# Dilated bias rows spread in SBUF and stored whole, bias tables loaded in the second even stage, and the samples' feed-forward state rows handled in the prompt's stage

## The diff under test

The dilated rows are built in SBUF: ScalarE writes each exponential a second time, with the dilation as its step, into a zeroed tile `dil`, and one DMA stores the tile as all of `LD`. The four stores of zeros and the four strided stores go. The loads of the tables move from the place between the first and the second even stage to a place in the second, behind its load for EO0. GpSimd issues the first 8 casts before it writes zeros, and zeroes `tp11` later. The samples' state rows are loaded, transposed and copied during the down projection of the prompt stage before (P3, ffn), in two halves of 2816 columns at partitions 0 and 64; the new state rows are stored in two halves as well.

```diff
...
         return order[:n]
+
+    def coming(self, n):
+        return [self.ring[(self.turn + i) % len(self.ring)] for i in range(n)]
 
...
     B.tp = [None if t[0] == "n" else K.buf("tp%d" % i, [128, 512]) for i, t in enumerate(TABLES)]
+    K2 = Arena(nc, keys, mark)
+    B.dil = K2.buf("dil", [4, 4, 1024])
     B.wst, B.near = K.buf("wst", [128, 4, 128]), K.buf("near", [8, 3, 4, 8])
...
     B.act = A.buf("ffn_P_act", [128, 22, 512], BF16)
+    turned = A.pos
     B.up = [A.buf("ffn_P_up%d" % i, [128, 2, 514]) for i in range(2)]
...
     A.pos = mark + 4096
-    B.act, B.hs = A.buf("ffn_S_act", [128, 22, 128], BF16), A.buf("ffn_S_hs", [128, 44, 32])
+    B.act = A.buf("ffn_S_act", [128, 22, 128], BF16)
     A.pos = free
...
     B.c0t = [A.buf("ffn_S_c0t%d" % i, [128, 2, 128]) for i in range(3)]
-    at = A.pos
-    B.stg = A.buf("ffn_S_stg", [32, 5632])
-    A.pos = at
-    B.ost = A.buf("ffn_S_ost", [32, 5632])
+    A.pos = turned
+    B.stg = A.buf("ffn_S_stg", [96, 2816])
+    A.pos = turned
+    B.ost, B.hs = A.buf("ffn_S_ost", [96, 2816]), A.buf("ffn_S_hs", [128, 44, 32])
 
...
         sp.e.dma_start(out=N.LU[g], in_=B.zt[:, 0:640]).then_inc(*lu.up(("zu", g), 16))
-    for g in range(4):
-        sp.e.dma_start(out=N.LD[g], in_=B.zt[:, 0:1024]).then_inc(*lu.up(("zd", g), 16))
-    sp.wait_ge(lu, ("zd", 3))
+    sp.wait_ge(lu, ("zu", 2))
     for g in range(3):
...
         sp.e.dma_start(out=N.LU[g, :, 128:257], in_=B.ebv[0:4, g, :]).then_inc(*lu.up(("u", g), 16))
-        nj = 129 if g < 2 else 33
-        ldv = N.LD[g]
-        sp.e.dma_start(out=bass.AP(ldv.tensor, ldv.offset + 8, [[1024, 4], [DIL[g], nj]]), in_=B.ebv[0:4, g, 0:nj],
-                       allow_slow_non_contiguous=True).then_inc(*lu.up(("d", g), 16))
-    ldv = N.LD[3]
-    sp.e.dma_start(out=bass.AP(ldv.tensor, ldv.offset + 128, [[1024, 4], [4, 129]]), in_=B.ebv[0:4, 2, :],
-                   allow_slow_non_contiguous=True).then_inc(*lu.up(("d", 3), 16))
+    sp.e.dma_start(out=N.LD.rearrange("t h x -> h t x"), in_=B.dil[0:4, :, :]).then_inc(*lu.up("d", 16))
 
...
     B, lu = N.par, N["st_lu"]
-    sp.wait_ge(lu, ("d", 3))
+    sp.wait_ge(lu, "d")
     for ti, t in enumerate(TABLES):
...
     pool.e.memset(B.zt[:], 0.0).then_inc(*up("zt"))
-    for ti, t in enumerate(TABLES):
-        if t[0] == "c":
-            pool.e.memset(B.tp[ti][:], 0.0).then_inc(*up(("tp", ti)))
+    pool.e.memset(B.dil[:], 0.0).then_inc(*up("dil"))
 
...
     B, up = N.par, N["pool_par"].up
+    pool.wait_ge(N["st_lu"], "d")
+    pool.e.memset(B.tp[11][:], 0.0).then_inc(*up(("tp", 11)))
     pool.wait_ge(N["ld_late"], "all")
...
 
+DILATED = {0: [(0, 8, 1, 129)], 1: [(1, 8, 4, 129)], 2: [(2, 8, 16, 33), (3, 128, 4, 129)]}
+
+
 def act_params(N, act):
+
     B = N.par
+    act.wait_ge(N["pool_par"], "dil")
     for g in range(3):
...
         act.wait_ge(N["pe_par"], key)
-        act.e.activation(out=B.ebv[0:4, g, :], in_=N.bank(key)[0:4, 0:129], func=AF.Exp).then_inc(*N.frees(key, "act_par", key))
+        ps = N.bank(key)
+        for t, at, step, nj in DILATED[g]:
+            act.e.activation(out=tok(B.dil[0:4, t, at:at + 1], 0, [[step, nj]]), in_=ps[0:4, 0:nj], func=AF.Exp)
+        act.e.activation(out=B.ebv[0:4, g, :], in_=ps[0:4, 0:129], func=AF.Exp).then_inc(*N.frees(key, "act_par", key))
 
...
         load_x(N, sp, "P", 1, range(2, 4))
+    if (kind, g) == GROUPS[1]:
+        sp_tables(N, sp)
     sp_load_w(N, sp, WNUM[place, "EO1"])
...
         sp_load_w(N, sp, WNUM[place, "U%d_%d" % (l, b)])
-        if kind == "S" and b == 0:
-            wait_border(N, sp, place)
-            sp.e.dma_start(out=B.stg[:], in_=dr["sffn"][l].rearrange("i r c -> (i r) c")).then_inc(*N["ld_sffn"].up(l, 16))
     for o in range(8):
         sp_load_w(N, sp, WNUM[place, "D%d_%d" % (l, o)])
+        if before_s_ffn(place) and o == 4:
+            sp.wait_ge(N["dve_ffn"], ("act", kind, g, l, 21))
+            sp.wait_ge(N["pool_ffn"], ("halo", kind, g, l, 21))
+            src = dr["sffn"][l].rearrange("i r c -> (i r) c")
+            for q in range(2):
+                sp.e.dma_start(out=N.ff["S"].stg[64 * q:64 * q + 32, :], in_=src[:, DFF * q:DFF * q + DFF]).then_inc(
+                    *N["ld_sffn"].up(l if q else (l, q), 16))
         if kind == "S" and o == 1:
-            sp.wait_ge(N["dve_ffn"], ("ost", l, 40))
-            sp.e.dma_start(out=dr["s_ffn"][l].rearrange("i r c -> (i r) c"), in_=B.ost[:]).then_inc(*N["st_sffn"].up(l, 16))
+            sp.wait_ge(N["dve_ffn"], ("ost", l, 42))
+            dst = dr["s_ffn"][l].rearrange("i r c -> (i r) c")
+            for q in range(2):
+                sp.e.dma_start(out=dst[:, DFF * q:DFF * q + DFF], in_=B.ost[64 * q:64 * q + 32, :]).then_inc(
+                    *N["st_sffn"].up(l if q else (l, q), 16))
     if kind == "P" and g == 3:
...
                 for gv in range(2):
-                    pool.wait_ge(N["dve_ffn"], ("hs", l, 16 * ((gv * 22 + j) // 16)))
+                    pool.wait_ge(N["dve_ffn"], ("hs", l, 22 * gv + 16 * (j // 16)))
                     ins = pool.e.tensor_copy(out=u[:, gv, :, 0:2], in_=B.hs[:, gv * 22 + j, :].rearrange("p (i r) -> p i r", r=2))
...
         N.wfree[i] = ("pe_ffn", key)
+
+
+def before_s_ffn(place):
+    return place[2] == "ffn" and place[0] == "P" and stage_after(place) == ("S", 0, "ffn", place[3])
+
+
+OST_PARTS = [(22 * q + c, min(4, 22 - c)) for q in range(2) for c in range(0, 22, 4)]
+HS_PARTS = ((0, 16), (16, 6), (22, 16), (38, 6))
+
+
+def pe_sample_rows(N, pe, l):
+
+    B = N.ff["S"]
+    pe.wait_ge(N["ld_sffn"], l)
+    for (c0, n), bank in zip(HS_PARTS, N.coming(len(HS_PARTS))):
+        key = ("hs", l, c0)
+        ps, freed = N.claim(key, bank)
+        pe_wait_bank(pe, N, freed)
+        for i in range(n):
+            q, c = (c0 + i) // 22, (c0 + i) % 22
+            s = slice(64 * q, 64 * q + 32)
+            mm = pe.e.transpose(out=ps[:, i * 32:(i + 1) * 32], in_=B.stg[s, c * 128:(c + 1) * 128], identity=N.ident[s, s])
+        mm.then_inc(*N["pe_ffn"].up(key))
 
...
         pe_io(N, pe, place, b)
-        if kind == "S" and b == 0:
-            pe.wait_ge(N["ld_sffn"], l)
-            for c0 in range(0, 44, 16):
-                n = min(16, 44 - c0)
-                key = ("hs", l, c0)
-                ps, freed = N.claim(key)
-                pe_wait_bank(pe, N, freed)
-                for i in range(n):
-                    c = c0 + i
-                    mm = pe.e.transpose(out=ps[:, i * 32:(i + 1) * 32], in_=B.stg[0:32, c * 128:(c + 1) * 128], identity=N.ident[0:32, 0:32])
-                mm.then_inc(*up(key))
     pe_down(N, pe, place, 0, range(21))
...
         pe.wait_ge(N["pool_ffn"], ("halo", kind, g, l, 21))
-        for c0 in range(0, 44, 4):
+        for c0, n in OST_PARTS:
             key = ("ost", l, c0)
...
             pe_wait_bank(pe, N, freed)
-            for i in range(4):
+            for i in range(n):
                 mm = pe.e.transpose(out=ps[0:32, i * 128:(i + 1) * 128], in_=B.ho[:, c0 + i, :, :].rearrange("p i r -> p (i r)"), identity=N.ident[:])
...
         pe_down(N, pe, place, o, range(22))
+        if before_s_ffn(place) and o == 5:
+            pe_sample_rows(N, pe, l)
         pe_sum_y(N, pe, place, o - 2)
...
     dve_border(N, dve, stage_before(place))
-    if kind == "S":
-        for c0 in range(0, 44, 16):
-            n = min(16, 44 - c0)
-            key = ("hs", l, c0)
-            dve.wait_ge(N["pe_ffn"], key)
-            dve.e.tensor_copy(out=B.hs[:, c0:c0 + n, :], in_=N.bank(key)[:, 0:n * 32].rearrange("p (c r) -> p c r", r=32)).then_inc(*N.frees(key, "dve_ffn", key))
     prow = 4 * l
...
     if kind == "S":
-        for c0 in range(0, 44, 4):
-            key = ("ost", l, c0)
+        for c0, n in OST_PARTS:
+            key, s, c = ("ost", l, c0), slice(64 * (c0 // 22), 64 * (c0 // 22) + 32), 128 * (c0 % 22)
             dve.wait_ge(N["pe_ffn"], key)
-            dve.e.tensor_copy(out=B.ost[:, c0 * 128:(c0 + 4) * 128], in_=N.bank(key)[0:32, 0:512]).then_inc(*N.frees(key, "dve_ffn", key))
+            dve.e.tensor_copy(out=B.ost[s, c:c + 128 * n], in_=N.bank(key)[0:32, 0:128 * n]).then_inc(*N.frees(key, "dve_ffn", key))
     dve_ahead(N, dve, place)
+    if before_s_ffn(place):
+        dve.wait_ge(N["pool_ffn"], ("halo", kind, g, l, 21))
+        for c0, n in HS_PARTS:
+            key = ("hs", l, c0)
+            dve.wait_ge(N["pe_ffn"], key)
+            dve.e.tensor_copy(out=N.ff["S"].hs[:, c0:c0 + n, :], in_=N.bank(key)[:, 0:n * 32].rearrange("p (c r) -> p c r", r=32)).then_inc(
+                *N.frees(key, "dve_ffn", key))
 
...
             sp_ffn(N, sp, kind, g, l)
-        if (kind, g, what) == ("P", 0, "even"):
-            sp_tables(N, sp)
     sp_copy_piece(N, sp, len(COPY_PIECES))
...
     pool_params(N, pool)
+    pool_cast(N, pool, 8)
     pool_table_zeros(N, pool)
```

## What the kernel has to compute

```python
C_PATTERNS = ((128, 1), (512, 4), (2048, 16))       # (window, dilation) of three groups

def odd_mixer(h, kv_bufs, w_in, rel_bias, ...):
    ...
    for g, (window, dilation) in enumerate(C_PATTERNS):
        ...
        J = window // dilation + 1
        bias = rel_bias[t5_bucket(dilation * jnp.arange(J)), g * C_HEADS:(g + 1) * C_HEADS]
        o_g, lse_g = dilated_attn(q[:, :, g], kv_full, offset, window, dilation, bias)

def dilated_attn(q, kv_full, offset, window, dilation, bias):
    # a query attends to keys at distances 0, d, 2d, ..., window
    ...
    s = jnp.einsum('bqhd,bqjhd->bqhj', qb, kv_sel[:, :, :, 0]) + bias_hj[None, None]

def conv_ffn(h, buf, w_up, dw_w, dw_b, w_down):
    up = h @ w_up                                    # 1024 -> 2 * 2816
    c, buf_new = causal_dwconv(up, buf, dw_w, dw_b)  # 3 taps; buf: the last 2 rows of up
    g, val = jnp.split(c, 2, axis=-1)
    return (jax.nn.gelu(g) * val) @ w_down, buf_new

def trunk(x, ...):
    for layer in range(2):                           # layer 0: even_mixer, layer 1: odd_mixer
        x = x + rmsnorm(mixer(rmsnorm(x)))
        x = x + rmsnorm(conv_ffn(rmsnorm(x), ffn_buf[layer]))
```

## Where the time went without the edit

| | before |
|---|---|
| time, median of 3 runs | 3030.12 us (3021.83 to 3065.43) |
| the profiled execution's own time | 3020.57 us |
| its span, slowest core | 3019.0 us (cores 2997.6 to 3019.0) |
| granted TensorE clock, mean of the cores | 0.773 to 0.779 of full speed |
| busy: TensorE, VectorE, ScalarE, GpSimd | 69%, 57%, 44%, 13% of the span |
| chain of waits, share: TensorE, VectorE, "issue", DMA, ScalarE, SyncE's queue | 31%, 26%, 16%, 15%, 5%, 4% |
| SyncE issues the table loads | 242.88 to 297.70 us |
| TensorE's table matmuls | from 425.57 us |
| E3's matmuls end in the second even stage (the last slot is free) | 344.37 us |
| the sample feed-forward stages' loads of the state rows start | 1988.86 and 2924.13 us |
| DMA share of the core's 16 engines, 1978 to 1989, 1989 to 2000, 2000 to 2010 us | 0.39, 0.74, 0.60 |
| the same, 2010 to 2050 and 2050 to 2090 us | 0.97, 0.95 |

### Profiler output for the unedited kernel

How to read it: one execution, slowest core, us unless ns; L and a number is a source line. 1 busy time by engine, 2 the same in 40 slices (tenths; PEclk the granted TensorE clock), 3 DMA queues, 4 the chain that set the end, 5 groups by cost and what they waited for, 6 DMA issues and landing times.

```text
span 3019.0 us, 41609 instructions; the slowest of 8 cores (2997.6 to 3019.0 us)
## 1 busy us (share of the span) xinstructions
PE 2086.2 (69%) x12721; PEld 1133.3 (38%) x12721; DVE 1707.2 (57%) x2929; ACT 1326.5 (44%) x2679; POOL 384.4 (13%) x702
## 2 busy tenths in 40 slices
PE   4424449897585888975643599867585567799875
PEld 2211214343342334432212244345353357644445
DVE  1854586593334757496966786652434422285924
ACT  2233146574333656535341575542333311174824
POOL 2000202321000112000000021120000022220302
PEclk9657659999775989976766699877685655599977
DMA  9999984799991557641215348578231476664435
GB/s 156 173 92 98 166 94 148 144 226 188 180 157 62 181 158 225 202 161 49 98 45 159 126 167 250 148 224 229 98 120 52 139 258 248 248 208 152 140 121 204
DMA packets 192926, 474.74 MB, mean 157 GB/s; under 512 B 62683, under 2 KB 133641, under 8 KB 166575
## 3 DMA queue, kind: packets, MB, share of 16 engines
q1 hardware_dynamic: 77639, 402.05, 43.8%
q0 software_dynamic: 112048, 64.53, 18.7%
q10 hardware_dynamic: 3024, 5.51, 0.5%
HBM read 501.31 MB, written 156.33 MB: 218 GB/s over the span
## 4 chain that ended last, share of the span: by engine, by line
PE 31%; DVE 26%; issue 16%; DMA 15%; ACT 5%; SPq 4%; POOL 1%; DVEq 1%; another core or an unknown queue 1%; ACTq 0%; POOLq 0%
PE ps L1694 9%; DVE ffn_P_c0t L1822 7%; PE ps L1103 7%; DMA wslot<-wsc 6%; DMA od_S_cst<-c 4%; DVE ffn_P_act L1831 3%; DVE ev_P_cc L1499 3%; PE ps L1121 3%; DMA wsc<-w_in_even 2%; DVE yT_P L1058 2%; DMA p_kv<-od_P_kvs 2%; PE ps L2118 1%; PE ps L2067 1%; DVE od_P_pT L2302 1%; DVE hT L1022 1%
## 5 line engine op out<-in xcount | busy, mean ns | idle before, releaser
L1103 PE MATMUL ps<-hT,wslot 128*128 128x512 bf16 (+1 forms) x4760 | 919.8, 356 | 63.0 <-DMA wslot<-wsc 26.0
L1103 PEld LDWEIGHTS ps<-hT,wslot 128*128 128x128 bf16 x4760 | 443.7, 102 | 525.2 <-issue 91.5
L1694 PE MATMUL ps<-ffn_P_act,wslot 128*128 128x512 bf16 x1408 | 337.1, 396 | 72.6 <-DVE ffn_P_act L1831 67.3
L1499 DVE SCALAR_TENSOR_TENSOR ev_P_cc<-ev_P_ub,cbp,ev_P_cc 128x512 f32<-128x512 f32 x480 | 326.0, 744 | 0.5
L1776 ACT ACTIVATE ffn_P_c0t<-ps,ffnp 128x512 f32<-128x512 f32 x352 | 277.5, 788 | 90.0 <-DVE ffn_P_act L1831 90.0
L1058 DVE TENSOR_TENSOR yT_P<-yT_P,rstd_post 128x512 f32<-128x512 f32 x128 | 86.8, 688 | 384.9 <-ACT rstd_post L1008 384.9
L1825 DVE SCALAR_TENSOR_TENSOR ffn_P_c0t<-ffn_P_up,ffnp,ffn_P_c0t 128x512 f32<-128x512 f32 x352 | 264.4, 751 | 38.0 <-DVE ffn_P_c0t L1822 1.8
L1822 DVE SCALAR_TENSOR_TENSOR ffn_P_c0t<-ffn_P_up,ffnp,ffn_P_c0t 128x512 f32<-128x512 f32 x352 | 262.4, 745 | 3.6 <-ACT ffn_P_c0t L1776 3.6
L1694 PEld LDWEIGHTS ps<-ffn_P_act,wslot 128*128 128x128 bf16 x1408 | 141.6, 101 | 260.0 <-issue 109.5
L1773 ACT COPY ffn_P_up<-ps 128x512 f32<-128x512 f32 x352 | 206.8, 587 | 7.8 <-PE ps L1103 7.8
L1132 ACT COPY yT_P<-ps 128x512 f32<-128x512 f32 x128 | 74.9, 585 | 251.4 <-PE ps L1694 166.1
(11 more groups left out here) (331 smaller groups left out, 2850.8 us busy)
## 6 DMA issues: line engine op xcount, KB each, us to landing
wslot<-wsc SPq DMA_DIRECT2D x165, 1024.0 KB, 7.2
s_kv<-c SPq DMA_DIRECT2D x128, 510.0 KB, 7.8
wslot<-wsc SPq DMA_DIRECT2D x80, 704.0 KB, 6.4
od_S_cst<-c SPq DMA_DIRECT2D x16, 2048.0 KB, 9.6
wsc<-w_up POOLq DMA_DIRECT2D x44, 512.0 KB, 121.7
od_S_cst<-c SPq DMA_DIRECT2D x16, 1024.0 KB, 6.4
s_kv<-c SPq DMA_DIRECT2D x32, 504.0 KB, 13.4
wslot<-wsc SPq DMA_DIRECT2D x25, 512.0 KB, 8.5
```

What stands on the lines that cost most here:

```text
L1103: mm = pe.e.matmul(ps[0:M, 0:T], lhsT=w[:, k, col0:col0 + M], rhs=N.hT[:, k, 0:T], start=(k == 0), stop=(k == 7))
L1499: ins = dve.e.scalar_tensor_tensor(out=cc, in0=uj, scalar=N.cbp[:, c, j:j + 1], in1=cc, op0=ALU.mult, op1=ALU.add)
L1694: mm = pe.e.matmul(N.down[o][:, 0:T], lhsT=w[:, j, :], rhs=B.act[:, j, :], start=(j == 0), stop=(j == 21))
```

## Forecast, written ahead of the run

Bounds: the activations' load in the first even stage, a weight load in the second, weight loads at almost full DMA in the sample feed-forward. 10 + 30 - 3 + 10 = 47 us, from 3030 to 2983 us, between 2955 and 3015.

## Measured

The edit saved 1.4% of the run time.

The changed kernel takes 2979.18 us (median of 4 runs, 2972.41 to 2983.54); the kernel before, run beside it, 3025.97 us. The ratio is 0.9856, with a 95% interval of 0.9817 to 0.9894. A second comparison on another chip, in five rounds, gave 0.9802 (0.9756 to 0.9848). In some executions of either kernel the cores of one or both dies run at a lower granted clock and take longer; every ratio here is taken without these, so this one is not 2979.18 over 3025.97, where one such execution of 3065.43 us is counted in. The profiled execution's span is 2977.2 us on the slowest core (2943.3 to 2977.2), 3019.0 before.

What follows compares the result with a forecast made beforehand.

Steps and rivals of the forecast that it cites:

- The strided stores: End of the first even stage: without the four-byte pieces, about a third of 32 us goes, 10 us saved.
- The moved table loads: Second even stage: the weight load goes out near 271 us and lands near 290, not 321.00: 30 us saved.
- The new wait for tables: Second even stage, before the table matmuls: some 80 us against 55 us of issuing, a possible short wait, 3 us lost.
- The samples' rows: Two sample feed-forward stages: about 12 us of idle DMA time back, prompt stage takes transposes; net 5 us each, 10 us.
- The way to the other side: Second even stage: tables land late under casts, hold TensorE 60 us, nothing else saved; about 3050 us; chance of slower 0.04.

## Looking back

### Why the prediction was right, and where its steps missed

The forecast was 2983 us, in 2955 to 3015, within 2% of before; measured were 2979.18 us and 1.4% less. The sum of 47 us came out near (44 us by the ratio, 46.8 between the medians) in part by luck: three savings were taken somewhat too small (10, 30 and 10 us for some 14, 34 and 14) and one loss much too small (3 us for 12 to 17), and these errors cancel. Marks and medians below are over the 8 cores, in one profiled execution of each kernel.

**The main cause.** Three waits for DMA left the path, one in each place. The first two, dilated rows stored whole and table loads moved behind the next weight loads, make up most: together, without the feed-forward part, they gave ratios of 0.9817 and 0.9872 on two chips, where the full change gave 0.9802 beside the latter and 0.9856 in its own comparison. They work by one path: the start of the value projection in the second even stage moved from 313.6 to 266.2 us (medians of the cores), and at the end of the table matmuls, where the next norm starts, 30.5 us of these 47.4 remain. The feed-forward part, the samples' state rows handled in the prompt's stage, adds 12.0 us in the medians of runs on one chip, 14.4 us by the lengths of its two stages.

**The strided stores.** The prediction took 10 us, a third of the 32 us in which the next group's activations are issued and land, and held that the weight casts set the rest. The place and the mechanism were right; the size was too small and the reason for it wrong. With the four strided stores left out and nothing else changed, the two loads of activations are issued in 0.36 us each and land in 10 to 12 us on every core, against issues of up to 11.29 us and landings of 19 to 29 in the kernel before, while the casts still run. The 32 us are those of two loads: the first is issued from 179.88 us for 11.29 us, and the second, issued behind it, lands at 212.21. After the change both are issued and landed in 12.4 us (187.20 to 199.55 us on the slowest core), so 20 us went and not 10. On two of the eight cores before, the issue was not held at all (0.36 us), and the loads still took 21 to 25 us to land. The next stage's norm starts at 199.5 us, against 212.6 in the kernel before and 220.7 and 224.5 in two other kernels with the strided stores: 13 to 25 us. DMA queues from 150 to 220 us in the kernel before (packets, MB, share of 16 engines):

```profile
q0 software_dynamic: 10302, 5.19, 105.3%
q1 hardware_dynamic: 1621, 1.16, 30.6%
```

and in the kernel with the rows stored whole and nothing moved (the same stretch):

```profile
q0 software_dynamic: 13719, 6.92, 106.6%
q1 hardware_dynamic: 605, 1.27, 7.2%
```

A thousand packets fewer, for as many bytes, take a quarter of the engines' time. Four stores of 0.5 to 2 KB each, in four-byte pieces, held up a megabyte behind them. The Trainium skill's page "DMA: Bandwidth & Descriptors", in its section on specifications, says that transfers under 512 bytes make the DMA engine read, modify and write; the trace agrees that such stores are dear, but cannot show that this is the mechanism. The casts, at 105 and 107% in either kernel, did not keep the activations from landing in 11 us.

**The moved table loads.** The prediction had TensorE's wait for the weight block end near 290 us and saved 30 us. With the first stage's gain it ended at 266.2 us; net of that gain the term is 33.8 us (47.4 less 13.6). That step was right, and 4 us too small.

**The new wait for tables.** This is the step that failed. The prediction put it at 3 us, because 80 us lay between the last free slot and the table matmuls, against 55 us of issuing. The gap was read a little wide: the first table matmul before the change starts at 415.68 us and not at 425.57, so it was 71 us. In the changed kernel the 17 loads take 84.9 us to issue, 303.46 to 388.33 us, and the last lands 20 us later still, at 408.7 us, when TensorE has been done with all the others since 390.6. On this core, the slowest, that is a wait of 18.27 us. From the first matmul of the table section to the norm behind it the eight cores take 20.0 us in the median before and 32.3 after: 12.3 us are lost, none on three cores and 20.8 on the slowest; by the marks over all cores (47.4 us gained, 30.5 left) it is 16.9. The error was to carry the 54.8 us of issuing over to another place as if it belonged to the loads, and to leave out the landing. The issue time belongs to the place as well: with the loads alone moved it was 85.0 us, and with the rows stored whole and the loads in their old place 57.2. The loads now follow eight weight blocks, issued from 231.70 to 303.38 us. The casts are no busier there (55.9% of the engines' time against 60.3%), so what in the new place makes the issuing longer stays open. What the runs do show is that it takes the small pieces: with the same tables read in whole rows, behind the same blocks, eleven of twelve loads were issued in 10.2 us, and the wait went on all cores. At this place that was 15.7 us sooner in the median; six stages later nothing of it was to be seen, and P1's odd mixer was 9 us longer, with a longer wait for its store of keys and values.

**The samples' rows.** The prediction took net 5 us a stage, 10 in all: 12 us of idle DMA time recovered, less 5 us of transposes and 1 to 2 us of waiting in the prompt's stage. Measured were some 7 us a stage (115.2 to 108.3 and 133.4 to 125.9 on one chip). The mechanism was right: at the stage border the DMA share went from 0.39 to 0.89, and right behind it from 0.74 to 1.03. The cost was taken too high: the 44 transposes took 4.87 us before, behind TensorE's wait and with its granted clock at 0.50 (the level of 1.2 GHz). Amid the down projection of the prompt's stage the first set took 3.59 us on the slowest core, behind a wait of 1.4 us and at a granted clock of 0.67, and the second 2.62 us, without a wait and at 1.00 (the level of 2.4 GHz). On the other cores the first set took 2.7 to 4.5 us, behind waits of up to 3.2 us, and the second 2.7 to 3.1.

**The way to the other side**, tables that hold TensorE for 60 us, was the right place to look at: the wait was real and, with 18.27 us on the slowest core, six times the forecast, yet at most 26 us on any core of the full change.

**What stays open.** Alone, the stored rows gained 0.24% and the moved loads 0.52%; together 1.3% on one chip and 1.8% on another, and both intervals lie above the sum of 0.76%, though the two single gains have intervals of their own, of 0.15 and 0.24%. Kernels with the strided stores reach the second stage's norm anywhere between 208 and 233 us by core and execution, those without between 194 and 206, so a part of this may be scatter that only the stores bring; no run here shows it.

### What to carry to other kernels

A store or load in pieces of a few bytes is paid by the large transfer issued behind it, on the same queue: price the queue, not the small transfer. If such loads are moved, their issue time must be taken anew for the place where they will stand, with what is ahead of them in the queue and what other transfers run there; here it went from 55 to 85 us. And what is saved early in a long chain is to be looked for at its end: 15.7 us saved in the second stage could not be found six stages on.

### What was not expected of the hardware

- Issuing a DMA that costs 0.36 us on a free queue took up to 11.29 us behind strided stores, and 2 to 7 us each for table loads in pieces of 512 bytes and less. The Trainium skill's page "DMA: Bandwidth & Descriptors", in the section "Issuing engines are not separate DMA queues", says that the time to issue is usually small beside the transfer. Here the issue took 11.29 of the 28.5 us that one load of activations needed to land, and the 17 table loads took 84.9 us to issue, where the last landed in 27.72, so it was not small, and the measurement decides.
- 512 KB of activations, in rows of 4 KB, landed in 11 us while the casts had the DMA engines at over 100% of their share, so a high share of many small cast packets did not by itself mean a landing of 20 us and more.
- The same 44 transposes took 4.87 us after an idle stretch, at a granted clock of 0.50, and amid other matmuls 3.59 us at 0.67 and 2.62 us at 1.00.
